# Top-k threshold search in sparse attention: the last counting pass replaced by a running record on GpSimd

### Which function is being tuned?

```python
def block(args):                       # 128 queries of 4096
    qb, iqb, iwb, qpos = args
    scores = indexer_scores(iqb, iwb, ik)
    scores = jnp.where((key_pos[None, :] <= qpos[:, None])[None], scores, -jnp.inf)
    _, idx = lax.top_k(scores, n_sel)  # n_sel = 256
    valid = idx <= qpos[None, :, None]
    return selected_attention(qb, gather_rows(k, idx), gather_rows(v, idx), valid)
```

### Which lines change?

Pass 32 goes. In each of the other 32 decisions GpSimd also writes how far the count lies over 256 (`over`), takes a large number off it where the threshold was accepted or leaves it where it was refused, and keeps the maximum (`best`). The last refused candidate is the final threshold plus one, so `best` ends with its count, and `need` is made from it after pass 31. The comparison now yields plus or minus a half instead of the step or zero, and the threshold is moved by that times the step.

```diff
-        found = lambda t, i: 33 * len(before(t)) + i
+        found = lambda t, i: 32 * len(before(t)) + i
-        PIECES = [("pass", i) for i in range(16)] + [("spread", 0), ("build", 0)] + [("pass", i) for i in range(16, 33)]
+        PIECES = [("pass", i) for i in range(16)] + [("spread", 0), ("build", 0)] + [("pass", i) for i in range(16, 32)]
...
-                        if i == 32:
-                            ch.link(e.tensor_scalar(kk[:, x], cA[:, x], -0.5 * BIG, (n_act / 2 - TOPK - 0.5 + SHIFT) * BIG, ALU.mult, ALU.add))
-                        else:
-                            ch.link(e.tensor_scalar(kk[:, x], cA[:, x], 0.5, (2 * TOPK - 0.5 - n_act) / 2, ALU.mult, ALU.add))
+                        ch.link(e.tensor_scalar(kk[:, x], cA[:, x], 0.5, (2 * TOPK - 0.5 - n_act) / 2, ALU.mult, ALU.add))
                     e.wait_ge(sem("found", t), found(t, i) + 1)
                     earlier = before(t)[-1:]
-                    if i == 32:
-                        for x_ in earlier:
-                            e.wait_ge(s["kept"], x_ - 1)
-                        e.tensor_scalar(need[:, x], cD[:, x], BIG, (SHIFT - TOPK - 0.5) * BIG if alone(t) else kk[:, x], ALU.mult, ALU.add).then_inc(sem("needed", t), 1)
-                        return
+                    enough = TOPK - 0.25 if alone(t) else kk[:, x]
                     step = float(1 << (15 - i % 16))
-                    ch.link(e.tensor_scalar(dlt[:, x], cD[:, x], TOPK - 0.25 if alone(t) else kk[:, x], step, ALU.is_ge, ALU.mult))
-                    moved = e.tensor_scalar(thr[:, x], dlt[:, x], thr[:, x], -max(step / 2, 1.0), ALU.add, ALU.add)
+                    ch.link(e.tensor_scalar(dlt[:, x], cD[:, x], enough, 0.5 if step > 1 else 1.0, ALU.is_ge, ALU.subtract))
+                    e.tensor_scalar(over[:, x], cD[:, x], enough, None, ALU.subtract).then_inc(sem("read", t), 1)
+                    moved = e.tensor_scalar(thr[:, x], dlt[:, x], step, thr[:, x], ALU.mult, ALU.add)
...
-                        ch.link(e.tensor_scalar(eqv[:, x], thr[:, x], 0.5, None, ALU.add))
-                        e.tensor_scalar(thr1[:, x], thr[:, x], 1.0, None, ALU.add).then_inc(sem("thr", t), 1)
+                        e.tensor_scalar(eqv[:, x], thr[:, x], 0.5, None, ALU.add).then_inc(sem("thr", t), 1)
                         e.tensor_scalar(big[:, x], thr[:, x], BIG, None, ALU.mult).then_inc(sem("thr", t), 1)
+                    if i == 0:
+                        ch.link(e.memset(best[:, x], FAR / 2 - TOPK + 0.25))
+                    e.wait_ge(sem("read", t), found(t, i) + 1)
+                    ch.link(e.tensor_scalar(over[:, x], dlt[:, x], -FAR if step > 1 else -FAR / 2, over[:, x], ALU.mult, ALU.add))
+                    ch.link(e.tensor_scalar(best[:, x], over[:, x], best[:, x], None, ALU.max))
+                    if i == 31:
+                        for x_ in earlier:
+                            e.wait_ge(s["kept"], x_ - 1)
+                        e.tensor_scalar(need[:, x], best[:, x], BIG, (SHIFT - FAR / 2 - 0.25 - 0.5) * BIG, ALU.mult, ALU.add).then_inc(sem("needed", t), 1)
...
-                        count(t, i, keys, thr[:, x] if i < 32 else thr1[:, x], i + 2)
+                        count(t, i, keys, thr[:, x], i + 2)
```

More of the change, by code:

```diff
@@ L655, in phase_attend @@
         thr = sb("at_thr", [P, 2]); cD = sb("at_cnt_dve", [P, 2]); cA = sb("at_cnt_act", [P, 2]); kk = sb("at_kk", [P, 2]); dlt = sb("at_delta", [P, 2])
-        nb = sb("at_nb", [P, 2]); thr1 = sb("at_thr1", [P, 2]); big = sb("at_big", [P, 2]); eqv = sb("at_eqv", [P, 2]); need = sb("at_need", [P, 2])
+        nb = sb("at_nb", [P, 2]); big = sb("at_big", [P, 2]); over = sb("at_over", [P, 2]); best = sb("at_best", [P, 2]); eqv = sb("at_eqv", [P, 2]); need = sb("at_need", [P, 2])
         pD = pb("at_pD", [P, 2, CUT]); pS = pb("at_pS", [P, NKV, CUT]); pT = pb("at_pT", [P, NKV, CUT]); pW = pb("at_pW", [P, CUT]); pO = pb("at_pO", [P, CUT])
         names = ("setup picked wm wcol wready iq0 iq1 iq2 iq3 q0 q1 q2 q3 bigw dot relu wsum wev equal under kept qk ttr rowmax exp tr evac pv oev ot norm stored own pool_own "
-                 "thr0 thr1 cnt0 cnt1 found0 found1 needed0 needed1").split()
+                 "thr0 thr1 cnt0 cnt1 found0 found1 read0 read1 needed0 needed1").split()
         s = {n: ctx.enter_context(phase_semaphore(nc, "at_" + n)) for n in names}
@@ L663, in phase_attend @@
         FILL = 0.7
+        FAR = 16384.0
         STEPS = [[0], [1], *([30 - x, x] for x in (14, 13, 12, 11)), [31], [30], [29], [28], *([30 - x, x] for x in (3, 4, 5, 6, 7, 8, 9, 10)), [15], [2]]
@@ L688, in phase_attend @@
         event = lambda t, i: 35 * len(before(t)) + i
-        counted = lambda t, i: sum(1 if alone(x) else 34 for x in before(t)) + ((i >= 17) if alone(t) else i)
-        found = lambda t, i: 33 * len(before(t)) + i
+        counted = lambda t, i: sum(1 if alone(x) else 33 for x in before(t)) + ((i >= 17) if alone(t) else i)
+        found = lambda t, i: 32 * len(before(t)) + i
         sem = lambda name, t: s[f"{name}{side(t)}"]
         used = lambda t, a, b: slice(first(t) + a, first(t) + b)
-        PIECES = [("pass", i) for i in range(16)] + [("spread", 0), ("build", 0)] + [("pass", i) for i in range(16, 33)]
+        PIECES = [("pass", i) for i in range(16)] + [("spread", 0), ("build", 0)] + [("pass", i) for i in range(16, 32)]
         VECTOR, SCALAR = 1.042e-3, 0.834e-3
@@ L1110, in find @@
                                     e.wait_ge(sem("thr", y), event(y, 35))
-                                    e.wait_ge(sem("found", y), found(y, 33))
-                                    e.wait_ge(sem("cnt", y), counted(y, 34))
+                                    e.wait_ge(sem("found", y), found(y, 32))
+                                    e.wait_ge(sem("cnt", y), counted(y, 33))
                                     e.wait_ge(sem("needed", y), len(before(y)) + 1)
```

### Where does the old version spend its time?

One profiled execution on the slowest core, in us unless ns is written; L12 is line 12 of the kernel. 1 busy time (PEld: TensorE's weight loads), 2 busy tenths in 40 slices (PEclk: granted clock), 3 DMA queues, 4 the chain that ended last, 5 costly groups with the idle time before them and its releaser, 6 DMA issues. The chain is left out here.

```text
span 7003.8 us, 110087 instructions
## 1 busy us (share of the span) xinstructions
PE 6173.8 (88%) x36962; PEld 3843.9 (55%) x36962; DVE 4274.7 (61%) x9693; ACT 4097.0 (58%) x6372; POOL 1757.9 (25%) x4391
## 2 busy tenths in 40 slices
PE   6999999789999999999999989787999599999960
PEld 2888887234444444444444555484555466777740
DVE  1555555698998888989899986544666411011127
ACT  0555555788999999999999987222333122122225
POOL 0111111253311223333333322001111133333335
PEclk9999999999999999999999999879999699999985
DMA  6111111000000000000000000333332488888888
GB/s 219 44 43 47 45 47 32 10 8 6 8 8 6 6 6 6 7 7 9 9 9 8 8 7 8 128 121 100 105 101 97 152 333 328 322 340 338 329 307 305
DMA packets 283522, 703.88 MB, mean 101 GB/s; under 512 B 105461, under 2 KB 151541, under 8 KB 242324
## 3 DMA queue, kind: packets, MB, share of 16 engines
q0 software_dynamic: 69408, 432.04, 16.6%
q1 hardware_dynamic: 210464, 252.99, 11.0%
q10 hardware_dynamic: 3190, 13.05, 0.5%
HBM read 559.38 MB, written 138.74 MB: 100 GB/s over the span
## 5 line engine op out<-in xcount | busy, mean ns | idle before, releaser
L1097 DVE TENSOR_SCALAR_CACHE_REDUCE at_junk<-at_key,at_thr 128x1376 int8<-128x1376 f32 (+50 forms) x990 | 1483.8, 1507 | 56.3 <-POOL at_thr L859 29.3
L893 ACT ACTIVATE at_junk<-at_key,at_thr 128x1056 int8<-128x1056 f32 (+48 forms) x990 | 1106.9, 1121 | 73.0 <-POOL at_thr L859 54.0
L1156 DVE CUSTOM_DVE_ANT_0 at_sm<-at_pS,at_drop 128x512 f32<-128x512 f32 (+3 forms) x1136 | 715.2, 646 | 118.9 <-PE at_pS L983 117.0
L983 PE MATMUL at_pS<-keep_KT,at_q 64*128 64x512 f32 (+3 forms) x2304 | 614.2, 610 | 86.9 <-DVE at_mx L1156 83.1
L1014 PEld LDWEIGHTS at_pT<-keep_ident,at_sm 128*128 128x128 f32 x4224 | 462.2, 143 | 397.4 <-issue 361.3
L942 ACT ACTIVATE at_pt_sb<-at_pT 128x1024 f32<-128x1024 f32 (+2 forms) x576 | 547.4, 950 | 160.4 <-PE at_pT L1014 157.9
L1014 PE MATMUL at_pT<-keep_ident,at_sm 128*128 128x128 f32 x4224 | 591.6, 282 | 6.7 <-ACT at_sm L935 3.6
L1025 PE MATMUL at_pO<-at_pt_sb,keep_V 128*64 128x128 f32 x8448 | 592.5, 281 | 0.7 <-DVE at_oT L1169 0.7
L849 POOL TENSOR_SCALAR at_kk<-at_cnt_act 128x1 f32<-128x1 f32 x960 | 233.3, 243 | 1401.3 <-ACT at_junk L893 1295.1
L2182 DVE TENSOR_TENSOR ex_gu<-ex_pg,ex_sg 128x256 f32<-128x256 f32 x98 | 41.6, 425 | 886.1 <-ACT ex_sg L2164 886.1
L994 PE MATMUL at_pD<-keep_IKT,at_iq 32*128 32x512 f32 (+3 forms) x2060 | 557.2, 617 | 8.3 <-ACT at_relu L917 7.5
(11 more groups left out here) (447 smaller groups left out, 10492.8 us busy)
## 6 DMA issues: line engine op xcount, KB each, us to landing
scratch_ys<-ex_y SPq DMA_DIRECT2D x98, 512.0 KB, 2.7
scratch_x<-mx_x SPq DMA_DIRECT2D x33, 512.0 KB, 6.4
scratch_h<-mx_h SPq DMA_DIRECT2D x33, 512.0 KB, 2.7
cb_x<-scratch_x SPq DMA_DIRECT2D x33, 512.0 KB, 5.5
pj_x<-in_x_prompt SPq DMA_DIRECT2D x32, 512.0 KB, 3.4
mx_x<-in_x_prompt SPq DMA_DIRECT2D x32, 512.0 KB, 5.7
out_y_prompt<-cb_out SPq DMA_DIRECT2D x32, 512.0 KB, 4.5
scratch_qT<-pj_qT SPq DMA_DIRECT2D x33, 384.0 KB, 2.5
```

The lines of the kernel that those rows point to most:

```text
L893: e.activation(junk[:, used(t, at.start, at.stop)], src[:, at], ACT.Sign, bias=bias, scale=-1.0, accum_out=cA[:, x:x + 1]).then_inc(sem("c ...
L983: last = e.matmul(pS[:, kv, 0:w], Q[rows, t % 4, p, :], KT[rows, c * CUT:c * CUT + w], start=True, stop=True)
L1097: e.tensor_scalar(junk[:, used(t, 0, N)], src[:, 0:N], value, None, ALU.is_ge, ALU.add, accum_out=cD[:, x:x + 1]).then_inc(sem("found", t), 1)
L1156: e.tensor_tensor_reduce(sm[:, kv, at:at + w], pS[:, kv, 0:w], gone, -HD ** -0.5, -NEG, ALU.add, ALU.min, mx[:, pair(t, p) % 2, kv, c:c + ...
```

### How long did it take before?

| | |
|---|---|
| median of 3 runs | 7016.52 us (7007.66 to 7031.56) |
| the profiled execution: time, span | 7005.55 us, 7003.8 us |
| VectorE (DVE) busy | 4274.7 us, 61% |
| ScalarE (ACT) busy | 4097.0 us, 58% |
| TensorE (PE) busy | 6173.8 us, 88% |
| GpSimd (POOL) busy | 1757.9 us, 25% |
| first and last threshold move (line 859) | 1308.7 us, 4349.1 us |

### Faster or slower?

Change in run time: +1.6%.

With the change the kernel takes 7128.48 us (median of 4 runs, 7121.26 to 7132.76), against 7023.52 us before in the same comparison: ratio 1.0155, 95% interval 1.0139 to 1.0171. It is slower by some 105 to 109 us, where 26 us less was forecast.

The account below looks back on a forecast made before the run. VectorE and ScalarE, each busy 447 to 467 of 500 us in the prompt attention, were taken to bound it together; 36 us gained minus 10 us of waits gave about 26 us off 7016.5 us: 6990 us, range 6958 to 7025 us.

Parts of the forecast that it names:

- The added work lies on GpSimd, otherwise far from full.: In the prompt attention's threshold search, three short operations join each of 960 decisions, on an engine said to have room.
- Two of the operations come after the new threshold and matter only where the next decision is already waiting.: In each GpSimd decision, two added operations follow the threshold and seldom matter; the third, ahead of it, delays every threshold.
- An operation of that size: about 0.25 us.: On GpSimd, one added operation lasts about 208 ns, some 0.25 us with start gap; 240 us over 960 decisions if all exposed.
- Existing waits are small, because another tile's work fills the gap.: Counting passes lost only 29 us (VectorE) and 54 us (ScalarE) to the threshold; longer and new waits were put at 10 us.
- 36 us is what the end sees of 45 and 34 us.: Thirty fewer counting passes save about 45 us on VectorE and 34 us on ScalarE; 36 us comes off the kernel's time.
- The other side: Longer decisions hold up a pair's second tile: some 70 us new waits against 36 us gained, about 7050 us; slower: 0.12.

### Why was the prediction wrong?

The kernel became slower, 7128 us for 7024, because the three operations that the record adds to every decision on GpSimd cost far more than a counting pass: with the pass dropped and no record kept the kernel took 7010 us, with the record 7128 us, so the record costs about 118 us and the pass gives back about 9. Most of that cost, some 80 us, arises in the first two search steps, where the record makes GpSimd the engine that sets the pace. The forecast had put all that the record costs at 10 us.

**"The added work lies on GpSimd, otherwise far from full."** This step failed. Before the change it was true of the span (25% busy) and of the steps in which earlier tiles are attended. In the first two search steps (four tiles, nothing attended yet) one decision came every 1.85 us before (132 decisions in 244.7 us). GpSimd was busy 129 us of that time and waited 84 us for the two counts, so the counts set the pace and GpSimd had some 0.65 us to spare a decision; the rest is gaps between its short dependent operations. The three new operations take about 1.2 us a decision. A turn of six operations takes 2.25 us where nothing holds it up, longer than the counts need; 128 of them come to 288 of the 321 us measured. Most of the remaining 33 us fits the 36 us by which VectorE's operations other than counts held GpSimd up. GpSimd then ran with hardly a wait, and VectorE and ScalarE waited for it, 70 and 77 us: these two steps alone lost 77 us.

**"Two of the operations come after the new threshold and matter only where the next decision is already waiting."** The condition was right, and in the two steps it is met nearly every time: two tiles search by turns, so whatever follows one tile's threshold stands before the other's. With only these two operations taken out, the first two steps fell from 321 to 256 us and the kernel to 7043 us: they cost 86 us. The one ahead of the threshold, which the sum took for the dear one, costs about 33 us. With all three put behind the threshold, and the path from count to threshold as short as before, the kernel still took 7119 us.

**"An operation of that size: about 0.25 us."** Too low. Where nothing holds them up the new ones last 0.26 to 0.30 us, and with the gaps one takes about 0.4 us of a turn; with the hold-ups their means in the first two steps are 303 to 357 ns. The price had been taken from an operation with constants alone that takes 208 ns. The new ones read a further one-column operand, as do the comparison and the threshold move, whose means in the kernel before, hold-ups included, were 327 and 387 ns. The Trainium skill, "GPSIMD Engine Reference", Instruction dispatch, says that every instruction is dispatched in software, at a cost of an indirect call per instruction. The trace agrees that even the smallest operation has its price: 0.19 to 0.30 us for one element a partition.

**"Existing waits are small, because another tile's work fills the gap."** The waits of the counting passes for the threshold were read as a sum over all steps, 29 and 54 us. A small wait says that the supplier is in time, not by how much. What tells that is how long the supplier itself waited: GpSimd 84 us for the counts in the first two steps, some 0.65 us a decision, where the change added 1.2 us to each. With the change the counting passes of the whole kernel waited 133 us on VectorE and 170 us on ScalarE.

**"36 us is what the end sees of 45 and 34 us."** Wrong by itself. The work did go (46 us less counting on VectorE, 32 us less on ScalarE with the pass alone dropped), and the time fell by 9 us, 21 at most by the interval. With eight passes more left out each was worth 22 us, still only some six tenths of the mean of the two engines' savings. Both engines near nine tenths busy was read as both bounding the time. But what VectorE's idle time waits for in the later steps is mostly TensorE's products, and a shorter count lengthens that wait: of 268 us freed on VectorE there by eight more passes left out, 126 us went into it. With half as many of the products that nobody reads, TensorE's clock fell from 0.99 to 0.90 in the steps of pairs, and these took 57 us longer with VectorE and ScalarE as busy as before. TensorE's busy share (473 and 471 us in the two stretches of 500 us that the prediction read, above both engines) overstates how full it is, since those products are in it. Why the single pass gave 9 us and not 22 stays open; the interval nearly allows both.

**The other side.** The prediction also named a way to a slower kernel, the tail of one decision holding up the second tile of a pair, and this mechanism is the one that came. Its price was too low: 70 us of new waits, where 118 us came, and 36 us of gain against it, where 9 came.

Some 40 to 60 us of the record's cost lie in the later steps, where GpSimd is not full over a whole stretch (853 of 1321 us busy in the steps of pairs). How these divide between late thresholds, GpSimd's queue and VectorE holding GpSimd up wasn't settled.

### What carries over to other kernels?

An engine that answers between the passes of two others has a capacity in answers, not in busy share: take the stretch where least other work runs, divide it by the number of answers, and compare with the whole turn, gaps included, before adding to it. How long it waits for its requests there is the most that can be added, not what is free: here one operation of 0.4 us in a turn with 0.65 us to spare still cost 15 us in that stretch and about 33 us in all. Work put behind the urgent result is free only if the next request is later than its end; with two requesters by turns it seldom is. And time taken off two engines that are nine tenths busy is worth only what their waits for a third leave of it: here a quarter (one pass, with a wide interval) to six tenths (eight passes).

### What did the runs show of the hardware that was not expected?

GpSimd takes 0.19 to 0.30 us for an operation on one element a partition, and in the turn shown 0.09 to 0.15 us pass between one and the next, so that six of them make 2.25 us. Beside VectorE's operations other than counts the same operation can take as long as they do, 2.46 us beside one of 2.43 us, while the counts, which are most of VectorE's work in the first two steps, hold up none of them. And TensorE's granted clock could fall to a mean of 0.64 over the first two steps with no effect on their time (240.6 against 241.2 us), while 0.90 for 0.99 went with 57 us more on 1290 in the steps of pairs, where VectorE waits for TensorE's products.
